# Two norms evicted in another sequence, and three slab halves and two copies moved in their engines' queues

## The chip, the cores and the metric

One core of one Trainium2 chip runs the whole program. The time is the device time of one execution in microseconds (us); the median of several executions is the time of a kernel. The engines are TensorE (PE in the profile; its weight loads are PEld), VectorE (DVE), ScalarE (ACT), GpSimd (POOL) and SyncE (SP), which here only issues the loads of weights. Each engine takes its own instructions in the order in which they are written; engines wait for one another on semaphores.

## The reference

All is fp32, for T = 256 tokens of width D = 1024. Two transformer blocks follow each other. The first, cut to its steps:

```
h = h + 0.5 * swiglu(rms_norm(h), w_in, w_out)                       # ffn1
... attention of two kinds, gated:  h = h + merged @ w_out           # slabs wout0..3
h = h + 0.5 * swiglu(rms_norm(h), ffn2_w_in, ffn2_w_out)             # norm "n3", stage ffn2
gate = sigmoid(rms_norm(h) @ w_ple_gate)                             # norm "n4", slabs pgate0..3
h = h + gate * (p @ w_ple_proj)                                      # embedding gate; slabs pproj0, pproj1
```

The second block, cut in the same way:

```
u = rmsnorm(h)                                                       # norm "n5"
q, k, v, iq, ik, iw, z, xbc, dt, g1, g2 = split(u @ w_in)            # slabs q0..3, k, v, iq0, iq1, ik_dt, xbc0.., g0..
score = sum over index heads of relu(iq . ik) * iw                   # indexer
keys  = the 64 highest scores of each token                          # top-k
o = softmax attention of 16 heads (4 kv heads) over these keys       # attention loop
y = SSD over the causal convolution (4 taps) of xbc                  # conv runs beside the loop
h = h + gated merge of o and y @ wo                                  # slabs wo0..3
h = h + hierarchical MoE(rmsnorm(h)), 32 experts, 2 of a group       # norm "n6", router, moe
```

## The kernel before

The 256 tokens are two tiles of 128, and D is 8 chunks of 128 (KD). TensorE keeps fp32's precision by splitting each operand: the high half is a copy that ScalarE rounds to fp32r (`whi` of weights in `split_hi`, L502 and L526; `Uh` of activations, L649), the low half is the rest, which VectorE subtracts (`wlo`, L518 and L531; `Ul`, L658). Each product is three matmuls (`mm3`, L574 to L576): high by high, high by low, low by high.

Weights arrive as slabs of 1 MB (2048 columns of 128 partitions), in two halves of 512 KB, through three slots. SyncE loads slab i when the low halves of slab i-3 are done, ScalarE makes its high halves when PE has used slab i-3 (`slab_used`), VectorE its low halves when the high ones are there, and PE waits for `lo_done`. `hi_upto(name)` and `lo_upto(name)` (L536, L548) write, at the place where they stand, the split of all slabs through the second one after the name: `lo_upto("g1")` makes the low halves of xbc5, `lo_upto("xbc0")` those of xbc2, `lo_upto("pgate3")` those of q1. The order of slabs around the change is pproj0 and 1, pgate0 to 3, q0 to 3, k, v, iq0, iq1, ik_dt, xbc0 to 3, g0, g1, xbc4 to 11, g2 and on.

A norm of one tile (n3, n4, n5, n6) has these steps: ScalarE's square with a sum (`act_square`, L639), GpSimd's inverse root in two steps (`pool_rsqrt`, L717), VectorE's scaling into xn (`dve_scaled`, L651), eight transposes on PE into two banks, even and odd chunks (`pe_turn`, L661), eight evictions of ScalarE with the gain (`act_turned`, L644; chunk c waits for the low half of chunk c-2), and eight of VectorE for the low half (`dve_turned`, L655). Then PE multiplies chunk by chunk. `tokens_by_pairs` (L684) is PE's code for products with the activations as weights and two slabs at a time: in the first slab it takes chunk k of both tiles, then chunk k+1; in the pair's rest tile after tile. `made(t)` names the stage whose count each chunk waits for. It serves wout, pgate and wo. The norm that follows is turned for tile 0 in the midst of the last slab (`in_last`).

No planner orders the work: sequence and counts are written out by hand, one stream for each engine. The streams at the places of the change:

- n3, ScalarE (L1629 to L1636): square and eight evictions of tile 0, square of tile 1, two copies of the embedding projection (`ple_proj_out(0)`, L1624), evictions of tile 1. VectorE has these in `add_and_turn` (L2042): sums of pairs into X, the scaling of tile 0, low halves of the next slab, and at the end `half_lo(last, 1)` (L2056) before `dve_scaled(nm, 1)` (L2057). The same function serves n6, after wo.
- n4, ScalarE (L1639 to L1643): two squares, eight evictions of tile 0, two copies of the projection (`ple_proj_out(1)`), eight of tile 1; VectorE's low halves of tile 0 and then tile 1 (L2063, L2064). PE's first pgate slab takes the chunks of both tiles alternately.
- n5, ScalarE (L1655 to L1664): four evictions of tile 0, the last gate, four evictions, the square of tile 1, its evictions. VectorE (L2080 to L2088): `ple_add(3)` (the sum that the square needs), chunks 4 to 7, q1's low halves, the scaling of tile 1.
- Top-k (L2117 to L2119): xbc2's low halves, then the copy of the turned index key (IKT) out of its bank, on which the index scores of PE rest; then eight index sums (L2128), the rounds that take out maxima (L2143 to L2169), and the mask SELB.
- Attention loop: nine passes over q, two heads each. ScalarE (L1755): exponentials, copies of turned probabilities (L1749), copies for the convolution (L1706), high halves. VectorE (L2194): for each of two heads two maxima under the mask (L2179), then low halves, sums' reciprocals and the convolution (`conv`, L2138, six steps each). In the pass q = 0 it has `conv(2)`, `conv(3)` and then `lo_upto("g1")` (L2208). PE (L2738): scores of two heads (L2709, L2710), one xbc or g slab, transposes (L2716), values.
- n6, PE: eight idle matmuls (`idle_turns`, L754, on zeros) stand ahead of the transposes of its tile 1.

## Time and profile before

| | us |
|---|---|
| median of 3 runs | 1339.22 (1338.91 to 1340.22) |
| the profiled execution | 1341.35 |
| its span | 1339.5 |

| engine | busy us | share of the span | instructions |
|---|---|---|---|
| PE | 1298.7 | 97% | 9022 |
| PEld | 1186.3 | 89% | 9022 |
| DVE | 942.8 | 70% | 1369 |
| ACT | 769.6 | 57% | 1153 |
| POOL | 212.8 | 16% | 165 |

The profile is of one execution, and its times count from the start of the span. Busy times of engines overlap, so they don't add up to the span; a busy PE is not PE at its peak, as its ends are modelled and its clock is granted in two levels, 1.2 and 2.4 GHz (a granted clock of 0.50 and 1.00 in the rows). The DMA queues moved 263.44 MB at a mean of 197 GB/s. A releaser (`<-DVE sb_wlo L518`) is the instruction whose semaphore ended a wait.

### The profile page before, as it was taken

The numbers are of one execution on the slowest core, as the hardware profiler recorded it, in microseconds if no ns is written. First come the engines' busy times: TensorE is split into PE (matmuls) and PEld (weight loads), VectorE is DVE, ScalarE is ACT, GpSimd is POOL, SyncE is SP. The second block draws the span as 40 slices with busy tenths as digits, with TensorE's granted clock in tenths as the row PEclk, the third lists the DMA queues.
The fourth block names the chain that finished last, engine by engine and source line by source line (L and its number), as shares of the span: only waits on it lengthen the run. The fifth ranks groups of instructions, "written<-read, shape, count | busy, mean of one in ns | idle before, by whom it ended". The sixth has DMA issues, their size and how long they took to land.

```text
span 1339.5 us, 23084 instructions
## 1 busy us (share of the span) xinstructions
PE 1298.7 (97%) x9022; PEld 1186.3 (89%) x9022; DVE 942.8 (70%) x1369; ACT 769.6 (57%) x1153; POOL 212.8 (16%) x165
## 2 busy tenths in 40 slices
PE   8999999999998999999998999999999999999998
PEld 8999979888998999989998999989998788787876
DVE  6555575486567555566598785765766899999996
ACT  5334446565546333355655777436644777787774
POOL 1222220030001222220301442510002000202020
PEclk9999999999999999999999999999998999999999
DMA  9665644522445655544454444324555599999991
GB/s 314 218 195 192 195 146 162 188 95 96 134 142 166 211 189 192 185 139 153 144 164 126 150 142 144 99 92 158 167 182 191 213 404 368 341 373 338 372 344 43
DMA packets 73943, 263.44 MB, mean 197 GB/s; under 512 B 8320, under 2 KB 9600, under 8 KB 73728
## 3 DMA queue, kind: packets, MB, share of 16 engines
q1 hardware_dynamic: 72864, 260.39, 56.8%
q10 hardware_dynamic: 992, 1.86, 0.5%
q8 instruction: 58, 0.95, 0.3%
q14 instruction: 29, 0.24, 0.1%
HBM read 261.17 MB, written 1.05 MB: 196 GB/s over the span
## 4 chain that ended last, share of the span: by engine, by line
PE 73%; DVE 8%; ACT 3%; issue 1%; POOL 0%; DVEq 0%; ACTq 0%
PE bank L574 22%; PE bank L576 21%; PE bank L575 21%; DVE sb_wlo L531 4%; PE bank L2832 1%; PE bank L2807 1%; DVE sb_wlo L518 1%; ACT sb_Uh L649 1%; PE bank L666 1%; PE bank L2889 1%; PE bank L754 1%; PE bank L2716 0%; ACT sb_whi L526 0%; PE bank L2725 0%; PE bank L919 0%
## 5 line engine op out<-in xcount | busy, mean ns | idle before, releaser
L518 DVE TENSOR_TENSOR sb_wlo<-sb_raw,sb_whi 128x1024 fp32r<-128x1024 f32 (+2 forms) x304 | 384.9, 1310 | 159.7 <-ACT sb_whi L502 159.5
L502 ACT ACTIVATE sb_whi<-sb_raw 128x1024 fp32r<-128x1024 f32 (+3 forms) x308 | 302.3, 1033 | 216.9 <-PE bank L576 209.7
L574 PE MATMUL bank<-sb_Uh,sb_whi 128*128 128x256 f32 x1216 | 342.2, 281 | 9.1 <-DVE sb_wlo L518 5.5
L575 PE MATMUL bank<-sb_Ul,sb_whi 128*128 128x256 f32 x1216 | 337.2, 277 | 0.0
L576 PE MATMUL bank<-sb_Uh,sb_wlo 128*128 128x256 f32 x1216 | 337.2, 277 | 0.0
L574 PEld LDWEIGHTS bank<-sb_Uh,sb_whi 128*128 128x128 f32 x1216 | 230.0, 189 | 15.7 <-DVE sb_wlo L518 6.5
L575 PEld LDWEIGHTS bank<-sb_Ul,sb_whi 128*128 128x128 f32 x1216 | 230.2, 189 | 1.1 <-issue 0.2
L576 PEld LDWEIGHTS bank<-sb_Uh,sb_wlo 128*128 128x128 f32 x1216 | 230.2, 189 | 0.0
L574 PE MATMUL bank<-sb_whi,sb_Uh 128*128 128x256 f32 (+3 forms) x560 | 162.3, 290 | 6.7 <-DVE sb_Ul L658 5.3
L575 PE MATMUL bank<-sb_wlo,sb_Uh 128*128 128x256 f32 (+3 forms) x560 | 159.7, 285 | 0.0
L576 PE MATMUL bank<-sb_whi,sb_Ul 128*128 128x256 f32 (+3 forms) x560 | 159.5, 285 | 0.0
L574 PE MATMUL bank<-sb_whi,sb_hh 128*128 128x512 f32 x288 | 114.1, 396 | 4.0 <-DVE sb_hl L1040 4.0
L574 PEld LDWEIGHTS bank<-sb_whi,sb_Uh 128*128 128x128 f32 x560 | 107.6, 192 | 8.5 <-issue 3.6
L576 PE MATMUL bank<-sb_whi,sb_hl 128*128 128x512 f32 x288 | 112.5, 391 | 0.0
L575 PE MATMUL bank<-sb_wlo,sb_hh 128*128 128x512 f32 x288 | 112.4, 390 | 0.0
L575 PEld LDWEIGHTS bank<-sb_wlo,sb_Uh 128*128 128x128 f32 x560 | 107.8, 193 | 0.0
L576 PEld LDWEIGHTS bank<-sb_whi,sb_Ul 128*128 128x128 f32 x560 | 107.8, 192 | 0.0
L574 PE MATMUL bank<-sb_whi,sb_SUh 128*128 128x512 f32 x256 | 103.1, 403 | 0.7 <-DVE sb_wlo L531 0.7
L576 PE MATMUL bank<-sb_whi,sb_SUl 128*128 128x512 f32 x256 | 100.8, 394 | 0.0
L575 PE MATMUL bank<-sb_wlo,sb_SUh 128*128 128x512 f32 x256 | 100.5, 393 | 0.0
L531 DVE TENSOR_TENSOR sb_wlo<-sb_raw,sb_whi 128x1024 fp32r<-128x1024 f32 x74 | 88.6, 1219 | 6.4 <-ACT sb_whi L526 6.2
L526 ACT ACTIVATE sb_whi<-sb_raw 128x1024 fp32r<-128x1024 f32 x76 | 78.6, 1056 | 23.7 <-PE bank L576 23.7
(409 smaller groups left out, 2255.4 us busy)
## 6 DMA issues: line engine op xcount, KB each, us to landing
sb_raw<-in_slabs SPq DMA_DIRECT2D x162, 512.0 KB, 4.5
sb_raw<-in_ffn_in SPq DMA_DIRECT2D x88, 512.0 KB, 4.6
sb_raw<-in_moe_in SPq DMA_DIRECT2D x50, 512.0 KB, 5.8
sb_raw<-in_ffn_out SPq DMA_DIRECT2D x44, 512.0 KB, 4.0
sb_raw<-in_moe_out SPq DMA_DIRECT2D x26, 512.0 KB, 5.9
sb_deep_free<-in_moe_in SPq DMA_DIRECT2D x16, 512.0 KB, 5.6
sb_deep_uh<-in_moe_in SPq DMA_DIRECT2D x16, 512.0 KB, 5.4
sb_deep_ul<-in_moe_in SPq DMA_DIRECT2D x16, 512.0 KB, 6.0
```

Source lines behind the costliest of these rows:

```text
L502: nc.scalar.activation(whi[:, i % NSLOT, c], raw[:, i % NSLOT, c], ACT.Copy).then_inc(S("hi_done"), 1)
L518: nc.vector.tensor_tensor(wlo[:, i % NSLOT, c], raw[:, i % NSLOT, c], whi[:, i % NSLOT, c].bitcast(F32), ALU.subtract).then_inc(S("lo_done ...
L526: act.activation(whi[:, i % NSLOT, c], buffers[buffer_of[i]][:, c], ACT.Copy).then_inc(S("hi_done"), 1)
L531: dve.tensor_tensor(wlo[:, i % NSLOT, c], buffers[buffer_of[i]][:, c], whi[:, i % NSLOT, c].bitcast(F32), ALU.subtract).then_inc(S("lo_don ...
L574: pe.matmul(o, lh, rh, start=start, stop=False, skip_group_check=True)
L575: pe.matmul(o, lh, rl, start=False, stop=False, skip_group_check=True)
L576: return pe.matmul(o, ll, rh, start=False, stop=stop, skip_group_check=True)
L649: act.activation(Uh[:, c, tile_cols(t)], turn_out(nm, t, c), ACT.Copy, scale=gcol(gain, c)).then_inc(S(nm + "_hi"), 1)
L666: last = pe.transpose(turn_out(nm, t, c), xn[:, t, c * P:(c + 1) * P], ident)
L754: pe.matmul(bank[b][:, :], zero[:, 0:P], zero[:, :], start=True, stop=True, skip_group_check=True)
L2807: last = pe.matmul(bank[n % 4][:, h * P:(h + 1) * P], col, const("upto"), start=h == 0, stop=True, skip_group_check=True)
L2832: last = pe.matmul(bank[4 + v % 2][:, h * SP:(h + 1) * SP], EM(2 * v + h // 4)[:, h % 4 * P:(h % 4 + 1) * P], Xd[:, v % 2, h * SP:(h + 1) ...
```

## The change

Seven edits, in five stages; the arithmetic of every result stays the same.

1. n4: ScalarE's evictions and VectorE's low halves go by pairs of chunks, tile 0's chunks 0 and 1, tile 1's 0 and 1, tile 0's 2 and 3, and so on (`act_turned_pairs`, `dve_turned_pairs`); the two copies of the embedding projection come after all sixteen. PE's waits count in that order (`in_pairs`).
2. n3, ScalarE: the square of tile 1 stands between the evictions 5 and 6 of tile 0.
3. `add_and_turn` (n3 and n6), VectorE: the scaling of tile 1 stands ahead of the second low half of the slab.
4. n5, ScalarE: the square of tile 1 stands between the evictions 5 and 6 of tile 0.
5. Top-k, VectorE: the IKT copy stands ahead of xbc2's low halves.
6. Attention loop, VectorE: xbc5's low halves (`lo_upto("g1")`) stand after the instruction that makes SELB, ahead of the wait for it, no longer after `conv(3)`.
7. `made` takes the chunk and gives a stage and a count; for wout and wo these are the counts of before, for pgate those of the new order.

```diff
--- before.py
+++ after.py
@@ -648,6 +648,29 @@
                     act.wait_ge(*reach(nm + "_lo", KD * t + c - 1))
                 act.activation(Uh[:, c, tile_cols(t)], turn_out(nm, t, c), ACT.Copy, scale=gcol(gain, c)).then_inc(S(nm + "_hi"), 1)
 
+        def pairs_of_chunks():
+
+            return [(t, range(c, c + 2)) for c in range(0, KD, 2) for t in range(NT)]
+
+        def in_pairs(t, c):
+
+            return 2 * NT * (c // 2) + 2 * t + c % 2 + 1
+
+        def act_turned_pairs(nm, gain):
+            for t, chunks in pairs_of_chunks():
+                for c in chunks:
+                    act.wait_ge(*reach(nm + "_tr", 2 * t + c % 2 + 1))
+                    if c >= 2:
+                        act.wait_ge(*reach(nm + "_lo", in_pairs(t, c - 2)))
+                    act.activation(Uh[:, c, tile_cols(t)], turn_out(nm, t, c), ACT.Copy, scale=gcol(gain, c)).then_inc(S(nm + "_hi"), 1)
+
+        def dve_turned_pairs(nm, gain):
+            for t, chunks in pairs_of_chunks():
+                for c in chunks:
+                    dve.wait_ge(*reach(nm + "_hi", in_pairs(t, c)))
+                    dve.scalar_tensor_tensor(Ul[:, c, tile_cols(t)], turn_out(nm, t, c), gcol(gain, c),
+                                             Uh[:, c, tile_cols(t)].bitcast(F32), ALU.mult, ALU.subtract).then_inc(S(nm + "_lo"), 1)
+
         def dve_scaled(nm, t):
             dve.wait_ge(*reach(nm + "_r", t + 1))
             dve.tensor_scalar(xn[:, t], X[:, t], stat("norm", 4)[:, 2 + t:3 + t], None, ALU.mult).then_inc(S(nm + "_xn"), 1)
@@ -661,7 +684,8 @@
         def pe_turn(nm, t):
             pe.wait_ge(*reach(nm + "_xn", t + 1))
             for odd in range(2):
-                claim(turn_banks[nm][2 * t + odd], nm + "_lo", KD * t + KD - 1 + odd)
+                last_read = in_pairs(t, KD - 2 + odd) if nm == "n4" else KD * t + KD - 1 + odd
+                claim(turn_banks[nm][2 * t + odd], nm + "_lo", last_read)
                 for c in range(odd, KD, 2):
                     last = pe.transpose(turn_out(nm, t, c), xn[:, t, c * P:(c + 1) * P], ident)
                 last.then_inc(S(nm + "_tr"), 1)
@@ -694,8 +718,7 @@
                         if k in (0, KD // 2):
                             pe.wait_ge(*reach("lo_done", 2 * s0 + (2 if k else 1)))
                         for t in range(NT):
-                            stage, base, step = made(t)
-                            pe.wait_ge(*reach(stage, base + k // step + 1))
+                            pe.wait_ge(*reach(*made(t, k)))
                             last = mm3(bank[b[t]][:, 0:256], Uh[:, k, tile_cols(t)], Ul[:, k, tile_cols(t)], wh[:, k], wl[:, k],
                                        k == 0, k == KD - 1)
                     last.then_inc(S("slab_used"), 1)
@@ -1629,8 +1652,9 @@
             hi_upto("wout2")
             act_square("n3", 0, ("x2", 3))
             hi_upto("wout3")
-            act_turned("n3", 0, "ffn2_norm")
+            act_turned("n3", 0, "ffn2_norm", range(0, 6))
             act_square("n3", 1, ("x2", 4))
+            act_turned("n3", 0, "ffn2_norm", range(6, KD))
             ple_proj_out(0)
             act_turned("n3", 1, "ffn2_norm")
             act.preload_act_table(ACT.Silu)
@@ -1638,9 +1662,8 @@
             act.preload_act_table(ACT.Sigmoid)
             for t in range(NT):
                 act_square("n4", t, ("ffn2_x", 2 * t + 2))
-            act_turned("n4", 0, "ple_norm")
+            act_turned_pairs("n4", "ple_norm")
             ple_proj_out(1)
-            act_turned("n4", 1, "ple_norm")
             pgates = [f"pgate{c}" for c in range(4)]
 
             def ple_gate(n):
@@ -1658,8 +1681,9 @@
             hi_upto("pgate3")
             act_turned("n5", 0, "attn_norm_2", range(0, 4))
             ple_gate(3)
-            act_turned("n5", 0, "attn_norm_2", range(4, KD))
+            act_turned("n5", 0, "attn_norm_2", range(4, 6))
             act_square("n5", 1, ("x4", 4))
+            act_turned("n5", 0, "attn_norm_2", range(6, KD))
             act_turned("n5", 1, "attn_norm_2")
             act.preload_act_table_set("natural_log_exp_and_others")
             tok = lambda b, n, at=0: bank[b].rearrange("p (t n) -> p t n", t=NT)[:, :, at:at + n]
@@ -2052,16 +2076,15 @@
                 dve_turned(nm, 0, gain, range(0, 4))
                 add_pair(names, tile_done, 3, done)
                 dve_turned(nm, 0, gain, range(4, KD))
+                dve_scaled(nm, 1)
                 half_lo(last, 1)
-                dve_scaled(nm, 1)
                 dve_turned(nm, 1, gain)
 
             add_and_turn([f"wout{i}" for i in range(4)], "t_x2", "x2", "n3", "ffn2_norm")
             dve_ffn("ffn2", NF)
             dve_scaled("n4", 0)
             dve_scaled("n4", 1)
-            for t in range(NT):
-                dve_turned("n4", t, "ple_norm")
+            dve_turned_pairs("n4", "ple_norm")
 
             def ple_add(n):
                 dve.wait_ge(*reach("pg", n + 1))
@@ -2114,9 +2137,9 @@
             dve_rope("ik", ik4, 1, 0, R2, cos2, sin2)
             dve.wait_ge(*reach("ik_turn", 6))
             dve.tensor_copy(IKd[:], IKW[:, :, 0:HD].unsqueeze(2).to_broadcast([P, NT, 2, HD])).then_inc(S("ikd"), 1)
-            lo_upto("xbc0")
             dve.wait_ge(*reach("ikt_tr", 1))
             dve.tensor_copy(IKT[:], bank[ikt_bank][:, 0:T]).then_inc(S("ikt_ev"), 1)
+            lo_upto("xbc0")
             for h in range(IH):
                 dve.wait_ge(*reach("ix_r", h + 1))
                 for t, (lo, hi) in enumerate(((0, P), (P, 3 * P))):
@@ -2167,6 +2190,7 @@
                     lo_upto(("xbc1", "xbc2", "xbc3", "g0")[r // 2])
             dve.wait_ge(*reach("topk_taken", 2 * (TOPK // 8)))
             dve.tensor_scalar(SELB[:], SCO, TAKEN / 2, LOW, ALU.is_gt, ALU.mult).then_inc(S("selb"), 1)
+            lo_upto("g1")
             dve.wait_ge(*reach("selb", 1))
 
             mx, nmx, sm, rs = (stat(f"att_{k}", 32) for k in range(4))
@@ -2205,7 +2229,6 @@
                 if q == 0:
                     conv(2)
                     conv(3)
-                    lo_upto("g1")
                 else:
                     conv(3 + q)
             lo_upto("g2")
@@ -2624,7 +2647,7 @@
                     last = token_tile(slab_of[f"pproj{half}"], 4 + t, t, OMh, OMl, 2, 512)
                 last.then_inc(S("slab_used"), 1)
 
-            tokens_by_pairs([f"wout{i}" for i in range(4)], (0, 1, 2, 3), "x2", lambda t: ("mg_lo", 0, 2), "t_x2",
+            tokens_by_pairs([f"wout{i}" for i in range(4)], (0, 1, 2, 3), "x2", lambda t, k: ("mg_lo", k // 2 + 1), "t_x2",
                             (4, lambda: pe_turn("n3", 0)))
             pe.wait_ge(*reach("p_lo", 1))
             ple_proj(0)
@@ -2634,7 +2657,7 @@
             ple_proj(1)
             for t in range(NT):
                 pe_turn("n4", t)
-            tokens_by_pairs([f"pgate{c}" for c in range(4)], pg_bank, "pg", lambda t: ("n4_lo", KD * t, 1), "t_x4",
+            tokens_by_pairs([f"pgate{c}" for c in range(4)], pg_bank, "pg", lambda t, k: ("n4_lo", in_pairs(t, k)), "t_x4",
                             (6, lambda: pe_turn("n5", 0)))
 
             for t in range(NT):
@@ -2856,7 +2879,7 @@
                         pe.wait_ge(*reach("yt_lo", 16))
                     s_ = need(f"ws{q}{k}")
                     by_feature(s_, 4 + q, YTh, YTl, KD, 256, k0=KD * k, start=k == 0, stop=k == 1).then_inc(S("slab_used"), 1)
-            tokens_by_pairs([f"wo{i}" for i in range(4)], (0, 1, 2, 3), "x5", lambda t: ("m2_lo", 0, 2), "t_x5",
+            tokens_by_pairs([f"wo{i}" for i in range(4)], (0, 1, 2, 3), "x5", lambda t, k: ("m2_lo", k // 2 + 1), "t_x5",
                             (4, lambda: pe_turn("n6", 0)))
             need("router")
             claim(0, "oh", 1)
```

## Rows read from the trace of the kernel before

**Rows 1.** The page, the chain that ended last: share of the span by engine.
```profile
PE 73%; DVE 8%; ACT 3%; issue 1%; POOL 0%; DVEq 0%; ACTq 0%
```

**Rows 2.** Waits of PE: waiter, releaser; us in total, times, the longest.
```profile
PE bank L574 <- DVE sb_wlo L518: 6.9, 4, 3.9
```

**Rows 3.** Timeline, PE: start, us, instruction, [idle before <- releaser]; 722 to 750.
```profile
735.84 0.58 PE L574 MATMUL bank<-sb_Uh,sb_whi 128*128 128x256 f32 x1 [3.94 <-DVE sb_wlo L518]
...
745.80 0.50 PE L2709 MATMUL bank<-sb_KT,sb_QT 64*128 64x128 f32 x4
```

**Rows 4.** Timeline, DVE, 723 to 736.
```profile
725.48 0.29 DVE L2179 CUSTOM_DVE_ANT_0 sb_aw<-bank,sb_SELB 128x128 f32<-128x128 f32 x1 [2.10 <-PE bank L2710]
...
728.35 5.16 DVE L2138 SCALAR_TENSOR_TENSOR sb_XC<-sb_sgh,sb_G,sb_XC 128x255 f32<-128x255 f32 x12
...
733.43 2.35 DVE L518 TENSOR_TENSOR sb_wlo<-sb_raw,sb_whi 128x1024 fp32r<-128x1024 f32 x2
```

**Rows 5.** Timeline, ACT, 721 to 743.
```profile
721.27 1.99 ACT L502 ACTIVATE sb_whi<-sb_raw 128x1024 fp32r<-128x1024 f32 x2
...
731.24 0.60 ACT L1706 ACTIVATE sb_sgh<-bank 128x512 f32<-128x512 f32 x1 [1.11 <-DVE sb_XC L2138]
...
739.33 1.99 ACT L502 ACTIVATE sb_whi<-sb_raw 128x1024 fp32r<-128x1024 f32 x2
...
742.00 0.87 ACT L1749 ACTIVATE sb_aw<-bank 128x384 f32<-128x384 f32 x2 [0.68 <-PE bank L2716]
```

**Rows 6.** Timeline, ACT, 594 to 610.
```profile
594.70 3.34 ACT L649 ACTIVATE sb_Uh<-bank,sb_G 128x128 fp32r<-128x128 f32 x8 [1.36 <-PE bank L666]
...
597.95 1.08 ACT L1627 ACTIVATE sb_GT<-bank 128x512 f32<-128x512 f32 x2
...
602.25 3.89 ACT L502 ACTIVATE sb_whi<-sb_raw 128x1024 fp32r<-128x1024 f32 x4
...
607.85 2.01 ACT L502 ACTIVATE sb_whi<-sb_raw 128x1024 fp32r<-128x1024 f32 x2 [1.70 <-PE bank L576]
```

**Rows 7.** Timeline, PE, around 599.
```profile
599.72 0.58 PE L574 MATMUL bank<-sb_whi,sb_Uh 128*128 128x256 f32 x1 [3.16 <-DVE sb_Ul L658]
```

**Rows 8.** Windows: stretch, us, PE PEld DVE ACT POOL (instructions), PEclk, DMA, GB/s.
```profile
375.00:385.00 10.00, 8.33 (x58) 8.36 (x59) 8.40 (x12) 4.05 (x6) 0.00 (x0) 0.83 0.38 114
405.00:410.00 5.00, 2.51 (x19) 1.87 (x18) 2.89 (x6) 3.15 (x9) 1.01 (x2) 1.00 0.33 105
600.00:605.00 5.00, 5.00 (x24) 5.00 (x25) 3.50 (x8) 4.28 (x9) 0.00 (x0) 0.50 0.02 5
615.00:620.00 5.00, 5.00 (x44) 5.00 (x43) 4.23 (x6) 2.18 (x3) 0.00 (x0) 1.00 0.38 134
```

**Rows 9.** Timeline, PE, around 376 and around 407.
```profile
376.67 1.09 PE L2618 MATMUL bank<-sb_C,sb_aw 128*128 128x128 f32 x4 [2.12 <-DVE sb_GT L2024]
...
407.54 1.09 PE L666 MATMUL bank<-sb_C,sb_xn 128*128 128x128 f32 x8 [2.03 <-DVE sb_xn L653]
```

**Rows 10.** Timeline, DVE and ACT, n3.
```profile
402.82 0.68 DVE L2040 TENSOR_TENSOR sb_X<-sb_X,bank 128x512 f32<-128x512 f32 x1
...
404.38 1.05 ACT L642 ACTIVATE sb_xn<-sb_X 128x1024 f32<-128x1024 f32 x1
```

**Rows 11.** Timeline, ACT and PE, n5.
```profile
629.00 0.63 ACT L649 ACTIVATE sb_Uh<-bank,sb_G 128x128 fp32r<-128x128 f32 x2 [1.29 <-DVE sb_Ul L658]
...
631.29 0.36 PE L574 MATMUL bank<-sb_whi,sb_Uh 128*128 128x256 f32 x1 [0.50 <-DVE sb_wlo L518]
```

**Rows 12.** Timeline, DVE, the first index sums.
```profile
692.14 0.75 DVE L2128 SCALAR_TENSOR_TENSOR sb_aw<-sb_aw,sb_st,sb_C 128x128 f32<-128x128 f32 x2 [1.55 <-ACT sb_aw L1724]
```

**Rows 13.** Instructions of line 653, the scaling: min/median/max ns, first to last.
```profile
L653 DVE TENSOR_SCALAR sb_xn<-sb_X,sb_st x12: 745/754/2866, 6.4 to 1019.9; 128x1024 f32<-128x1024 f32 x12
```

**Rows 14.** Timeline, PE, n6.
```profile
1018.66 3.50 PE L754 MATMUL bank<-sb_zero 128*128 128x512 f32 x8
...
1022.78 1.09 PE L666 MATMUL bank<-sb_C,sb_xn 128*128 128x128 f32 x8 [0.62 <-DVE sb_xn L653]
```

## The prediction

> **What bounds the kernel.** I read the page's chain first, then TensorE's waits, then the timeline at each wait, engine by engine. In the chain 73% of the span is PE, 8% DVE, 3% ACT [rows 1]: a step off PE's path is free until PE stands still for it. PE waits little, but in a few places and long: four waits on low halves sum to 6.9 us, one of 3.9 us [rows 2]. Around them one looks for what was queued ahead of the awaited instruction, and for TensorE's granted clock: the same matmul takes twice as long at 1.2 GHz as at 2.4. The seven edits fall into five stages. Times are of the profiled execution: 1339.5 us of span plus 1.85 around it, 2.1 us above the median of the runs, 1339.22; I take the sum off that median.
>
> **Attention loop (the low halves of xbc5), a gain.** After the scores of heads 2 and 3, PE waits 3.94 us for them, until 735.84 [rows 3]. VectorE makes them at 733.43, behind twelve convolution steps of 5.16 us from 728.35, although it had idled 2.10 us before 725.48 [rows 4]. The edit puts them into that idle time. They need ScalarE's high halves, done at 721.27 + 1.99 = 723.26 [rows 5], so they run from 723.4 to 725.7: the first maximum, and all that is queued behind this wait (maxima, sums, convolution), is 0.2 us late; PE waits for none of that yet. The convolution ends at 733.7 and the second pair's maxima start there, not at 735.7: 2.0 sooner.
> PE may then start xbc5 when ScalarE has copied its bank out: 731.24 + 0.60 + 0.2 = 732.05 [rows 5]. At the full clock 44 matmuls fill 5 us [rows 8], 0.114 each: 24 of them are 2.8 us, six transposes some 0.8, 24 more 2.8: 738.5. Now ScalarE is late: its exponentials, conv copies and high halves follow the second pair's maxima, so all come 2.0 sooner; the high halves end at 739.33 + 1.99 - 2.0 = 739.3 and the two turned copies (0.87) at 740.2 [rows 5]. With the second head's values, by estimate 0.4 (four matmuls), PE begins the next pass at 740.7, where it was at 745.80 [rows 3]: **-5.1 us**. It is more than the wait, as the clock had fallen in it. From then on I estimate 8.1 us a pass for PE (48 matmuls at 0.114, and 2.6 of scores, transposes and values) against some 7 for ScalarE (1.99 of high halves, 0.60 and 0.87 of copies [rows 5], and by estimate 3.5 of exponentials and conv copies). Bounds: -2.0 if only VectorE's 2.0 counts, -6.0 if ScalarE is no limit.
>
> **Embedding gate (n4 chunk by chunk of both tiles), a gain that may be given back.** Now eight evictions of tile 0 run from 594.70 (3.34 us, 0.417 each), then two copies of the embedding projection (1.08), then tile 1; its first chunk comes so late that PE waits 3.16 us until 599.72 [rows 6, 7], and then works at the half clock [rows 8]: the first slab ends only at 607.8, where ScalarE's high halves are released [rows 6]. In turn, evictions 3 to 16 start from 595.8 (by estimate: the second tile's transposes end the short wait there), the last at 595.8 + 13 x 0.417 = 601.2; its low half is done 0.8 later, at 602.0 (an evicted chunk takes VectorE about what it takes ScalarE), and PE's last six matmuls (0.114 each [rows 8]) end at 602.7. The next wait: ScalarE first makes the two copies, now behind all 16, of 0.54 each, until 602.7 [rows 6]; it needs no copy for pgate1's first high half (3.89 / 4 = 0.97 [rows 6]), but that stands behind them in its queue: 603.7. The low half takes 2.35 / 2 = 1.18 [rows 4]: 604.9, and a hand-over more is 605.05. PE idles 2.1 us and starts the second slab at 605.05, not 607.8: -2.7 at the full clock.
> Whether the clock falls in that new idle time is open. It fell about an idle time of 2.12 us [rows 8, 9], and did not about one of 2.03 [rows 8, 9]; 2.1 lies nearer to the first, and PE's work just before has small holes. About the first, ten microseconds have a mean clock of 0.83: (1 - 0.83) x 10 / 0.5 = 3.4 us at the half clock [rows 8], which lose 1.7. About this very spot all of 600 to 605 was at the half clock [rows 8], with 24 matmuls instead of 44. I take one such fall, **-1.0**; bounds -2.7 (no fall) and +0.7 (two of them on end). The Trainium skill (TensorE: Matmul & The Clock Gate, section "What's actually happening") says that the moment at which the clock changes shifts from run to run; no row here shows that, and by it the forecast and rival A would change places between executions.
>
> **n3 (square of tile 1 ahead of two evictions, its scaling ahead of a low half), a gain.** The square needs VectorE's last sum, 402.82 + 0.68 = 403.50, and begins at 404.38, behind the two evictions [rows 10]. It gains 0.85; the low half (1.2) leaves the way of the scaling, which waits for GpSimd's root anyway. PE stands 2.03 us before these transposes [rows 9], and the chain goes on over the evictions into ffn2: **-0.9**, bounds -0.6 and -1.1 (0.25 to either side for the GpSimd steps between, an estimate). The two evictions and the low half come later; nobody asks for them before PE reaches tile 1's chunk 4.
>
> **n5 (square ahead of evictions 6 and 7 only), a loss.** ScalarE idles 1.29 us before those two [rows 11], as both they and the square wait for VectorE's ple_add(3). The square takes 1.05 [rows 10] but may begin before the eighth transpose ends, so I put the two evictions 0.8 later, an estimate. VectorE's queue is in order: chunks 6 and 7, q1's low halves, only then tile 1's scaling. PE already waits 0.50 for q1's low half [rows 11], now 0.7 more, as 0.1 of the 0.8 is slack. The earlier square gains nothing, because its scaling stands behind those low halves: **+0.7**, bounds 0 to +1.0.
>
> **Top-k stage (IKT copied ahead of xbc2's low halves).** The copy comes earlier, the low halves (2.35 [rows 4]) after it. VectorE idled 1.55 before 692.14 [rows 12]; now the low halves end in that time, and the index sums can start 0.2 sooner, by the little that the copy lets PE begin earlier. PE's last index matmuls wait for these through ScalarE: **-0.2**, bounds -0.7 and +0.3.
>
> **n6 (scaling ahead of moe's second low half).** The scaling took 2.87 us [rows 13] beside GpSimd's split of the next slab, as against 0.75 in the median of the twelve; that split needs the low half, so it now starts after the scaling. VectorE is done 2.1 us sooner. But PE, in order, first runs eight idle matmuls from 1018.66 for 3.50, at the half clock, and then waited only 0.62 [rows 14]: **-0.6**, bounds 0 and -2.0. The Trainium skill (SBUF — State Buffer, section "Who interferes with whom") says that such a VectorE instruction and GpSimd's hold the shared port in turn and the later one blocks fully; the 2.87 agrees, and by that rule alone one would book 2.1.
>
> The changed waits of wout and wo name the same counts as before. No DMA is moved; SyncE's loads wait for low halves, which come later in n3, n5, n6 and the top-k stage, at most by the 2.35 of one slab [rows 4]; I found no wait of ScalarE for a load near these stages. Without that cover ScalarE would be late by as much, some 2 us.
>
> **Sum.** -5.1 - 1.0 - 0.9 + 0.7 - 0.2 - 0.6 = -7.1: 1339.22 - 7.1 = **1332.1**, and 1334.2 for a profiled execution.
>
> **Rivals.**
> A: no fall of the clock in the gate: 1.7 less, 1330.4. For it speaks the 2.03 us without a fall; against it the holes before the gap. Chance 0.28.
> B: ScalarE paces the attention loop beyond the first pass, because the lead over it is used up: the gain is VectorE's 2.0, so 1339.22 - 7.1 + 3.1 = 1335.2. For it: my own working has PE wait 1.1 us for ScalarE. Against: some 7 us of its work in 8.1. Chance 0.14.
> C, slower: in every pass of the attention loop PE stands about 1 us before the values, among 64-column matmuls, and its clock falls each time; 3.4 us at the half clock cost 1.7 a pass. From five passes on the gain of 7.1 is gone; with eight it is 13.6, 1345.7. For it: falls also about short waits between small matmuls; against: from the second pass on ScalarE is ahead. Chance 0.07.
> D: no net change, as other stretches at the half clock come to lie otherwise and take back the gain (four further falls of 1.7 do; near the router's idle matmuls PE was at the half clock [rows 14]): 1339. Chance 0.10.
>
> **How the numbers follow.** The forecast has 0.41. Two tenths are to be left out: C, D and the far sides of A and B; with the rest of n6's -2.0 below A and one more fall of the clock above B the range is 1328.5 to 1336.9. No change is within 0.2%, 1336.5 to 1341.9, about what a measurement of this kernel tells apart: D, 0.10. Slower: C, 0.07. Faster: forecast, A and B, 0.83.
>
> **What would show it.** Right: no PE wait over 1 us for low halves near xbc5, a full clock there, about 5 us less between the first scores and the last pass's values; PE's first gate slab over some 5 us sooner, then a wait of about 2 us for pgate1's low half; a longer wait for q1's low half; n6's scaling 0.75 long, yet its transposes only 0.6 sooner. Wrong: a new wait of VectorE for xbc5's high half before the first maximum, PE waiting for turned copies in each pass, or a half clock in new places.

## The result, and the profile after

The changed kernel takes 1326.99 us (median of 4 runs, 1325.75 to 1328.95) against 1339.07 (1338.54 to 1340.22): 0.9911 of the time before, 95% interval 0.9893 to 0.9928, so 12.1 us less. The forecast was 7.1 less, with a range that ended at 1328.5: the sign is right, the time lies 1.5 us below the range. In what follows a fall is a stretch in which TensorE's granted clock is 0.50 and not 1.00.

The page's first part and its chain after (span 1325.8 us; the execution took 1327.57):

```profile
span 1325.8 us, 23084 instructions
PE 1290.6 (97%) x9022; PEld 1178.2 (89%) x9022; DVE 939.7 (71%) x1369; ACT 768.1 (58%) x1153; POOL 210.3 (16%) x165
...
PE 71%; DVE 9%; ACT 3%; issue 2%; POOL 0%; DVEq 0%; ACTq 0%
```

Every engine does as many instructions as before, yet PE is busy 8.1 us less: matmuls at the half clock count as long ones, and there are fewer of them. The chain is still PE's ([rows 1]). PE's waits after:

```profile
PE bank L574 <- DVE sb_wlo L518: 3.5, 4, 1.6
```

In [rows 2] that group had 6.9 us, the longest 3.9, which was in the attention loop. That one is gone.

**Attention loop.** PE, ScalarE and VectorE after; the three rows of PE answer to [rows 3]:

```profile
725.26 0.50 PE L2732 MATMUL bank<-sb_KT,sb_QT 64*128 64x128 f32 x4
726.45 0.36 PE L574 MATMUL bank<-sb_Uh,sb_whi 128*128 128x256 f32 x1 [0.25 <-ACT sb_sgh L1730]
734.03 0.71 PE L2748 MATMUL bank<-sb_aw,sb_V 128*64 128x256 f32 x3 [1.14 <-ACT sb_aw L1773]
735.11 0.50 PE L2732 MATMUL bank<-sb_KT,sb_QT 64*128 64x128 f32 x4
```

```profile
717.61 2.35 DVE L518 TENSOR_TENSOR sb_wlo<-sb_raw,sb_whi 128x1024 fp32r<-128x1024 f32 x2
719.88 0.28 DVE L2203 CUSTOM_DVE_ANT_0 sb_aw<-bank,sb_SELB 128x128 f32<-128x128 f32 x1
```

The low halves run in the gap ahead of the first maximum ([rows 4]), which follows at once: no new wait for the high half. PE waits 0.25 us for ScalarE's copy, then 1.14 for the turned copies, and stands at the next scores 9.85 us after the first ones, where it took 14.83.

**Embedding gate.** ScalarE after, against [rows 6], and PE's windows, against the row 600 to 605 of [rows 8]:

```profile
592.17 0.80 ACT L665 ACTIVATE sb_Uh<-bank,sb_G 128x128 fp32r<-128x128 f32 x2 [1.36 <-PE bank L690]
593.26 4.00 ACT L665 ACTIVATE sb_Uh<-bank,sb_G 128x128 fp32r<-128x128 f32 x14 [0.29 <-PE bank L690]
597.16 1.07 ACT L1650 ACTIVATE sb_GT<-bank 128x512 f32<-128x512 f32 x2
```

```profile
600.00:605.00 5.00, 4.50 (x37) 4.50 (x38) 5.00 (x6) 3.92 (x5) 0.00 (x0) 1.00 0.58 186
624.00:627.00 3.00, 2.70 (x13) 2.44 (x13) 2.60 (x3) 0.00 (x0) 0.00 (x0) 0.51 0.36 83
```

The fourteen evictions take 4.00 us, 0.286 each; in tile-by-tile order eight took 3.34, 0.417 each. The window that was at the half clock before is at the full one, with 37 matmuls instead of 24. PE waits once in it, 0.77 us, for pgate1's low half. The last window is n5's: there the granted clock has fallen, at three short waits of PE. In the timeline after, the first line is the gate's wait and the three others are n5's:

```profile
600.50 0.39 PE L574 MATMUL bank<-sb_whi,sb_Uh 128*128 128x256 f32 x1 [0.77 <-DVE sb_wlo L518]
...
622.00 0.36 PE L574 MATMUL bank<-sb_whi,sb_Uh 128*128 128x256 f32 x1 [1.28 <-DVE sb_Ul L681]
623.47 0.39 PE L574 MATMUL bank<-sb_whi,sb_Uh 128*128 128x256 f32 x1 [0.53 <-DVE sb_Ul L681]
624.95 0.55 PE L574 MATMUL bank<-sb_whi,sb_Uh 128*128 128x256 f32 x1 [0.30 <-DVE sb_wlo L518]
```

**n3 and n6.** The scaling's row after, and PE at the second transposes of n3 and n6:

```profile
L676 DVE TENSOR_SCALAR sb_xn<-sb_X,sb_st x12: 744/753/754, 6.3 to 1007.3; 128x1024 f32<-128x1024 f32 x12
```

```profile
405.00 1.09 PE L690 MATMUL bank<-sb_C,sb_xn 128*128 128x128 f32 x8 [0.94 <-DVE sb_xn L676]
...
1006.14 3.59 PE L777 MATMUL bank<-sb_zero 128*128 128x512 f32 x8
1009.52 1.16 PE L690 MATMUL bank<-sb_C,sb_xn 128*128 128x128 f32 x8
```

The one scaling of 2866 ns of [rows 13] is gone; n3's wait fell from 2.03 ([rows 9]) to 0.94; in n6 PE no longer waits, but its eight idle matmuls still take 3.59 at the half clock ([rows 14]).

**Stage by stage.** PE runs the same matmuls in the same order in all kernels that only reorder other engines, so the time between two of them can be compared. Each column is the time from the start of one matmul to that of another, the same two in all rows, in us: n3, tile 0's transposes to tile 1's; gate, n4's transposes to pgate1's first matmul; n5, tile 0's transposes to 100 matmuls on; topk, the index transposes to the next slab; loop, the two rows of [rows 3] with the scores (730.97 and 745.80 before); "to n6", from there to n6's transposes, which no edit touches; n6, tile 0's transposes to tile 1's; router, from there to 189 matmuls on, untouched too.

```
kernel               n3   gate     n5   topk   loop    to n6     n6  router
before             7.30  13.58  14.82   9.04  14.83   267.56   9.42   42.27
before_again       7.31  11.14  14.83   9.04  14.30   265.92   9.40   43.22
after              6.22   8.97  16.59   8.73   9.84   265.91   8.50   41.14
after_again        6.21   8.97  16.54   8.73   9.76   265.87   8.50   41.10
gate_only          7.30   8.97  14.83   9.06  13.66   265.85   9.40   41.00
gate_only_again    7.31   8.98  14.83   9.07  13.62   265.89   9.42   42.38
gate_two_deep      6.22  10.96  15.47   8.73   9.83   265.89   8.62   41.00
loop_only          7.30  12.64  14.83   9.07   9.83   265.92   9.41   42.38
all_but_n5         6.22   8.98  14.82   8.73   9.85   269.06   7.06   41.20
gate_and_loop      7.30   8.97  14.83   9.05   9.85   265.90   9.40   41.00
best               6.22   8.03  14.84   8.73   9.76   265.87   8.63   40.95
best_again         6.22   8.04  14.83   8.73   9.76   269.00   7.05   43.73
```

From before to after: -1.08, -4.61, +1.77, -0.31, -4.99, -0.92 in the edited stages, -10.1 together; -1.65 and -1.13 in the untouched ones; -0.8 in all the rest; -13.7 of span. Forecast for the edited ones: -0.9, -1.0, +0.7, -0.2, -5.1, -0.6.

### The profile page after: what moved, and what is told of

The parts are those of the page before. It is cut to its first block, busy times and chain, and to the rows that moved or that the text cites. A ratio compares the mean times of both kernels' runs of the same rounds, so it can differ in the third digit from the quotient of the medians.

```text
span 1325.8 us, 23084 instructions
## 1 busy us (share of the span) xinstructions
PE 1290.6 (97%) x9022; PEld 1178.2 (89%) x9022; DVE 939.7 (71%) x1369; ACT 768.1 (58%) x1153; POOL 210.3 (16%) x165
## 4 chain that ended last, share of the span: by engine, by line
PE 71%; DVE 9%; ACT 3%; issue 2%; POOL 0%; DVEq 0%; ACTq 0%
PE bank L574 21%; PE bank L576 20%; PE bank L575 20%; DVE sb_wlo L531 3%; DVE sb_wlo L518 2%; PE bank L2830 1%; PE bank L2855 1%; PE bank L690 1%; ACT sb_whi L502 1%; ACT sb_Uh L649 1%; PE bank L2912 1%; PE bank L2748 0%; ACT sb_whi L526 0%; DVE sb_XC L2161 0%; PE bank L942 0%
```

## The experiments

Times of several executions; kernels of one group ran on one chip, beside the kernel before, and the ratio is to that.

**First group: another profile of before, the gate, its depth, the loop.**

before_again, no edit:

> The kernel before, unchanged, for a second profile. Of the 13.7 us by which the span of after is shorter than that of before, about 4.3 us lie in stretches that no edit touches: near 376, 899 and 1028 us the first profile of before was at the half clock and the profile of after was not. Theory S (the falls scatter from execution to execution): the second profile shows another set of places, the time stays at 1339 within 0.2%, and the gain outside the edits is partly chance. Theory P (they belong to the position in time of each stretch and return in each execution): the same three places are at the half clock again.

Measured: 1340.39 us (1335.09 to 1344.38, 12 runs), ratio 1.0001 [0.998, 1.0021]. Theory S holds: of the three places only the one near 1028 us has a counterpart. Its window row in the gate, where the kernel before was at 0.50 with 24 matmuls ([rows 8]):

```profile
600.00:605.00 5.00, 5.00 (x44) 5.00 (x43) 3.89 (x7) 4.50 (x8) 0.00 (x0) 1.00 0.11 14
```

PE's wait there is the same 3.16 us as in [rows 7] (598.58 after it), with no fall behind it. So the gate of the kernel before takes 13.58 or 11.14 us by the execution, and one profile shows one of them. The wait (3.15 to 3.17 us) stands in five profiles of kernels with the old gate and nothing put into it: the clock fell at it for 6.8 us in one (before), for 3.4 in two (loop_only, norms_only) and not at all in two (before_again, topk_only). The executions tell the same by their mean granted clock: 1335.09 us at 0.991, 1344.38 at 0.982.

gate_only:

```diff
 # before, with this alone (ScalarE; VectorE and PE's counts likewise)
-            act_turned("n4", 0, "ple_norm")
+            act_turned_pairs("n4", "ple_norm")
             ple_proj_out(1)
-            act_turned("n4", 1, "ple_norm")
```

> The kernel before with the embedding gate's part alone (n4 in turn, copies of the projection after all sixteen). My working of the prediction gave -1.0 (bounds -2.7 and +0.7), with evictions 0.417 us apart. Theory D (depth): in turn an eviction no longer waits for the low half two evictions back but for one four back, so sixteen come 0.29 apart, the wait for pgate1's low half is under 1 us and the clock does not fall there: about -4.5 between the first transposes of n4 and pgate1's first matmul, 1334.5 in all. Rival (chance): the gain seen in after came from how the clock happened to lie; then it is about -1 to -2.7 here.

Measured: 1332.3 us (6 runs), 0.9941 [0.9917, 0.9964], -7.9 us. The stage is 8.97, as in after: -4.61 against the one profile of before, -2.17 against the other. Theory D has its spacing and its short wait; the total is more than either theory gave.

gate_two_deep:

```diff
 # after, in act_turned_pairs
-                    if c >= 2:
-                        act.wait_ge(*reach(nm + "_lo", in_pairs(t, c - 2)))
+                    if in_pairs(t, c) > 2:
+                        act.wait_ge(*reach(nm + "_lo", in_pairs(t, c) - 2))
```

> The changed kernel, but each eviction of n4 waits for the low half two evictions back in the new order, as in the order of before, instead of four back. Theory D: the evictions go back to about 0.42 apart, the last is about 2 us later, PE has holes in the first pgate slab and the forecast's wait of about 2 us for pgate1's low half appears; the time is 1.5 to 4 us above after's 1327.0, the upper end if the clock falls. Rival (the depth is not what gave the gain): spacing and time stay within 0.5 us of after's.

Measured: 1329.9 us (6 runs), 0.9925 [0.9901, 0.9948]. ScalarE and then PE of this kernel:

```profile
593.13 5.03 ACT L665 ACTIVATE sb_Uh<-bank,sb_G 128x128 fp32r<-128x128 f32 x12 [0.30 <-PE bank L690]
598.49 0.62 ACT L665 ACTIVATE sb_Uh<-bank,sb_G 128x128 fp32r<-128x128 f32 x2 [0.33 <-DVE sb_Ul L671]
```

```profile
602.35 0.39 PE L574 MATMUL bank<-sb_whi,sb_Uh 128*128 128x256 f32 x1 [1.70 <-DVE sb_wlo L518]
...
626.81 0.36 PE L574 MATMUL bank<-sb_whi,sb_Uh 128*128 128x256 f32 x1 [0.51 <-DVE sb_wlo L518]
```

5.03 / 12 is 0.419 again, and pgate1's low half is waited for 1.70. The stage takes 10.96, where the prediction's bound without a fall comes to 13.58 - 2.7 = 10.9: that working fits this kernel, not the changed one. The hand-over alone is worth 10.96 - 8.97 = 2.0 us, and the rival is out by the spacing and the stage. The clock did not fall here either, behind 1.70 us; this is one profile, of the fastest of the six executions. (The last line is n5's wait for q1's low half.)

loop_only:

```diff
             dve.tensor_scalar(SELB[:], SCO, TAKEN / 2, LOW, ALU.is_gt, ALU.mult).then_inc(S("selb"), 1)
+            lo_upto("g1")
...
                     conv(3)
-                    lo_upto("g1")
```

> The kernel before with the attention loop's edit alone (xbc5's low halves right after SELB is issued). Prediction: -5.1, so about 1334.0, with PE's next pass 5.1 us sooner after the first scores and no clock fall there. Rival B: only VectorE's 2.0 count, 1337. Rival (the gain needs the later stretches to move): more than 6, as falls of the clock further on vanish too, about 1332.

Measured: 1334.85 us (12 runs), 0.9961 [0.9943, 0.9978], -5.2. The stage is 9.83, as in after. The prediction holds. Rival B's 2.0 us (a ratio of 0.9985) lies outside the interval, and the stage rules it out too. The rival of more than 6 lies inside the interval; in this profile the later stages are no shorter for it (265.92 up to n6, as in before_again).

**Second group: the changed kernel again, and the small parts.**

after_again, no edit:

> The changed kernel, unchanged, for a second profile and its time beside the kernels of this study. Falls of the clock that no edit explains came and went between two profiles of the kernel before (near 376 and 899 us in the first alone), so theory S (scatter) expects one or two other places at the half clock here and single executions some 3 to 6 us apart; the median stays 11 to 14 us under the kernel before. The rival (the first measurement lay low by chance) expects 7 to 10 us.

Measured: 1327.54 us (1327.28 to 1329.71, 5 runs), 0.9908 [0.989, 0.9927]. The gain stands. The scatter does not: the executions of the changed kernel lie within 2.4 us here, those of the kernel before within 9.6 (1335.74 to 1345.3), and both its profiles fell at the same four places (266, 624, 1006 and 1044 us). Theory S was right for the kernel before; for this one these two profiles speak against it, and the third one (below) has its first fall at 197 us and the others at the same places.

all_but_n5:

```diff
 # after
-            act_turned("n5", 0, "attn_norm_2", range(4, 6))
+            act_turned("n5", 0, "attn_norm_2", range(4, KD))
             act_square("n5", 1, ("x4", 4))
-            act_turned("n5", 0, "attn_norm_2", range(6, KD))
```

> The changed kernel with the n5 edit undone (square of tile 1 behind evictions 6 and 7 again). My forecast: the edit costs 0.7 (wait for q1's low half), so -0.7; the profile of after also has a fall of the clock at 624 us right behind that wait, so theory D+clock expects -0.7 to -2.0 against after_again. Rival (the earlier square pays by the earlier scaling of tile 1): up to +0.4.

Measured: 1326.7 us (6 runs), 0.9906 [0.9888, 0.9924]: not told apart by time. By stage n5 is 14.82 again, 1.77 less, but a fall near 885 us, in a stage that nothing touches, takes 3.1 back (269.06 for 265.9). The fall near 1006 is missing in turn: n6's idle matmuls run at the full clock and n6 takes 7.06, 1.44 less. Its two windows in n5 and near 885:

```profile
620.00:625.00 5.00, 3.77 (x29) 3.62 (x30) 4.32 (x8) 1.67 (x4) 1.85 (x2) 1.00 0.19 37
885.00:890.00 5.00, 4.94 (x20) 4.18 (x21) 0.77 (x3) 0.00 (x0) 0.00 (x0) 0.57 0.01 3
```

norms_only (before with the n3 square and add_and_turn's order):

> The kernel before with the n3 square and the order of add_and_turn (n3 and n6) alone. Forecast -0.9 and -0.6, so -1.5 in the places, by the trace 1.0 before n3's second transposes and 0.8 before n6's; the time 1 to 2 under the kernel before. Rival (n6's transposes sooner also keep the clock up at the router, where the profile of after is 1.8 shorter near 1020 to 1030 us): 3 to 4 under.

Measured: 1337.41 us (12 runs), 0.9981 [0.9969, 0.9993], -2.5. Its n3 stage is 6.21 and its n6 stage 8.00, 1.1 and 1.4 less than before. The interval (0.9 to 4.2 us) does not exclude the rival's 3 to 4; in the profile the rival is out, as the router takes 44.27, longer than before's.

topk_only (before with the IKT copy ahead):

> The kernel before with the IKT copy ahead of xbc2's low halves alone. Forecast -0.2 (bounds -0.7 and +0.3); the traces of before and after differ by -0.9 at the first index scores and +0.6 behind them, so -0.3. By time alone it should be the kernel before's within 0.2%; a difference above that would be falls of the clock elsewhere and no work of this edit.

Measured: 1336.57 us (12 runs), 0.9983 [0.9967, 0.9998]; the stage is 8.73, -0.31. The time alone would say 0.3 to 4.4 us; the stage's 0.3 is all that can be put down to the edit.

**Third group: the gate's total, the clock by itself, the copies, a better version.**

gate_only_again, as gate_only:

> The kernel before with the gate's part alone, once more, on another chip. The first time gave 0.9941 of the kernel before (-7.9 us, six executions), where its own stage is 2.1 (against a profile of before without a fall of the clock there) to 4.5 us shorter (with one). Theory S (the rest came from falls elsewhere that scatter): the ratio comes to lie nearer to 0.997 (-4) this time. Rival (the gate's wait feeds falls further on, each time): again below 0.9950.

Measured: 1333.01 us (9 runs), 0.9951 [0.9933, 0.9968], -6.6. Between the two theories. The interval (4.3 to 9.0 us) holds the stage's 4.6 against the first profile of before, not the 2.2 against the second. In both profiles of this kernel the attention loop is at 13.6 instead of 14.3 to 14.8: the half clock at its wait lasts 3.4 us instead of 6.8, though the edit is 130 us ahead of it.

before_gate_filled:

```diff
 # before, in tokens_by_pairs
                         for t in range(NT):
+                            if done == "pg" and (k, t) == (0, 1):
+                                idle_turns(12, b[t])
```

> The kernel before, with twelve idle matmuls on zeros (about 2.6 us at the full clock) on PE ahead of tile 1's first chunk, in the wait of 3.16 us that the gate's part removes. The wait is still there, but PE is busy in most of it. Theory (the clock falls because PE stands still there): the stage stays at the full clock, PE's first gate matmuls 0.12 apart instead of 0.21; against executions with the fall 2.4 sooner, in the mean -1 to -2.5 us. Rival (a fall there has to do with the load of the small matmuls, or nothing to do with the wait): half clock at the place in the profile again, time as before within 0.2%, or up to 0.5 later if the idle matmuls overrun.

Measured: 1337.91 us (12 runs), 0.9982 [0.9965, 0.9998], -2.4. In its profile the stage is at the full clock:

```profile
600.00:605.00 5.00, 5.00 (x44) 5.00 (x43) 4.41 (x6) 5.00 (x7) 0.00 (x0) 1.00 0.27 80
```

One profile cannot show this, as before_again had no fall there either, and the interval just excludes no change, but not the rival's 0.2%. before_both_filled, below, tells them apart better, in the attention loop.

gate_copies_between (after with the two copies behind eight of the sixteen evictions):

> The changed kernel, but the two copies of the embedding projection stand after eight of the sixteen evictions of n4, not behind all. The prediction put the wait for pgate1's low half down to the copies standing ahead of its high half; the copies cost ScalarE the same 1.08 in either place. Expected: the second half of the evictions 1.08 later, a wait of PE of up to 1 us for chunk 4 instead of the 0.77 for pgate1, the time within 0.5 us of after_again. Rival (the place of the copies is what gave the gain, not the sequence of the evictions): 2 us or more above.

Measured: 1327.18 us (6 runs), 0.9912 [0.9888, 0.9936]. PE waits 0.43 for pgate1's low half instead of 0.77 and comes to it at the same point of the stage as in after (to 0.02 us), as the second half of the evictions is later. The rival is out: the sequence of the evictions gave the gain, not the place of the copies.

best:

```diff
 # after, without the n5 edit, and
+            hi_upto("pgate1", -2)
             ple_proj_out(1)
```

> The changed kernel without the n5 edit and with pgate1's high halves ahead of the two copies of the embedding projection on ScalarE. PE's wait of 0.77 for pgate1's low half should go, as that low half can start 1.08 sooner; with the 0.7 of the n5 edit that is about -1.5 against after_again (1327.5), 1326 in all. Rival: the copies then end 1.94 later and something waits for them (ple_add does), or the clock takes it back: 1327 or more.

Measured: 1325.25 us (1324.34 to 1325.62, 6 runs), 0.9893 [0.987, 0.9917]. The gate takes 8.03, and PE waits nowhere in it for longer than 0.2.

**Fourth group: how much is the clock, and whether the parts add up.**

before_both_filled (before_gate_filled, and in PE's attention loop):

```diff
+                if q == 1:
+                    claim(xbc_bank(5), "xb_ev", 16)
+                    idle_turns(16, xbc_bank(5))
                 need(side_slab)
```

> The kernel before with idle matmuls on zeros in both waits: twelve in the gate (as before) and sixteen (3.5 us at the full clock) ahead of xbc5's slab in the attention loop. Both waits end when they did, but PE is not still in them. Theory (the clock is a term of its own beside the wait): the loop's stage is 2.5 to 3 us shorter without any gain in the wait, the profile has no half clock near 730 us, and the time is 4 to 6 us under the kernel before, 2 to 3.5 under before_gate_filled. Rival (the gain of 5 in the loop is the waiting alone): as before_gate_filled, 0.9982.

Measured: 1334.32 us (12 runs), 0.9967 [0.9954, 0.9981], -4.4 (2.5 to 6.2), by the ratios some 2 below before_gate_filled, with intervals that overlap. Its window behind the wait, at 0.50 and 19 matmuls in the kernel before:

```profile
735.00:740.00 5.00, 5.00 (x46) 4.24 (x45) 3.16 (x14) 3.17 (x8) 3.12 (x4) 1.00 0.51 179
```

The first matmul of xbc5 starts 4.95 us after the scores, as in before_again, so the wait is no shorter; the loop takes 12.15 where before_again took 14.30. In all seven profiles with the loop's old order and nothing put into the wait the clock fell there (3.4 or 6.8 us), here it did not. The half clock at a wait is a term beside the wait, and the two together are worth 4.4 of the 12 us.

after_n5_filled:

```diff
 # after: bank 1 claimed with bank 0, and for q0's first tile
+                                      (4, lambda: idle_turns(5, 1)) if (t, i) == (0, 0) else None
```

> The changed kernel with five idle matmuls (1.1 us) on PE ahead of chunk 4 of q0's first tile, in the wait of 1.28 us. In three of the four profiles with the n5 edit and without a late gate the clock fell at 623 to 625 us, and in none without the edit. Theory (the short waits of 1.28, 0.53 and 0.30 add up to the fall): no fall there, -1.0 in the stage, 0.5 to 1 in the time. Rival (the fall hangs on the later waits alone): the fall stays, time as after_again within 0.2%.

Measured: 1329.45 us (1328.92 to 1330.95, 6 runs), 0.9933 [0.9916, 0.995]: 1.9 above after_again's 1327.54 by the medians, though the intervals of the ratios overlap. The fall at 624 is gone, and one near 885 has come:

```profile
620.00:625.00 5.00, 3.95 (x28) 3.27 (x27) 4.05 (x8) 1.66 (x4) 0.74 (x2) 1.00 0.16 25
885.00:890.00 5.00, 4.77 (x17) 3.74 (x17) 0.87 (x2) 0.00 (x0) 0.00 (x0) 0.50 0.01 3
```

The theory was right on the stage (15.41, 1.2 less) and wrong on the time; neither it nor its rival had a loss further on (270.48 up to n6, 4.6 more).

best_n5_filled:

> The best version so far (the changed kernel without the n5 edit, pgate1's high halves first) with the same five idle matmuls. Theory: it has no fall at 624 to give back, so within 0.2% of best, 1325.3. Rival: the matmuls overrun the wait and cost up to 0.3, or save a fall in some executions, up to -1.

Measured: 1325.02 us (6 runs), 0.9901 [0.9883, 0.9919]: the same as best, as its theory said.

gate_and_loop (before with these two parts):

> The kernel before with the gate's and the loop's parts together, none of the others. Alone they measured -7.9 and -6.6 (gate, two chips) and -5.2 (loop). If they add up: -11.8 to -13, all that after has, and norms, top-k and n5 together give nothing. Rival (the gate alone also takes part of the loop's half clock away, 3.4 us instead of 6.8 there in both of its profiles, so that the two share 1.7): -9.5 to -11.

Measured: 1327.01 us (1326.85 to 1330.44, 6 runs), 0.9921 [0.9902, 0.9939], -10.6 by the ratio (8.2 to 13.1) and -12.2 by the medians. That does not tell the sum of the two from the rival's 9.5 to 11. By time the two are not told apart from the whole change; the other parts give -1.08, +1.77, -0.31 and -0.92 in their stages, -0.5 together.

**Fifth group: the better version beside the changed one.**

> The changed kernel once more, beside best_again on one chip, which the two have not shared so far: 0.9908 to 0.9911 of the kernel before as measured twice, with a fall of the clock at 624 us again if it belongs to the n5 edit (two of two profiles so far).

> The changed kernel without the n5 edit and with pgate1's high halves ahead of the two copies. By stages 0.8 (no wait for pgate1) and 0.7 to 1.7 (n5) are saved: 1.5 to 2.5 under after_third. Rival (the saving is given back by a fall of the clock elsewhere, as after_n5_filled showed near 885 us): within 0.7 of after_third.

Measured: after_third 1327.75 us (1327.18 to 1328.32, 5 runs), 0.9918 [0.9896, 0.9939]; best_again 1325.86 (1323.54 to 1329.73, 6 runs), 0.9903 [0.9881, 0.9926]. The median is 1.9 lower, as expected, but the intervals overlap, and the profiled execution is its slowest: its stages to n6 and at the router are 3.1 and 2.8 longer than best's. So best is the faster one by its stages (0.94 in the gate, 1.7 in n5) and by its medians (1325.25, 1325.86, and 1325.02 with the idle matmuls, against 1326.99, 1327.54 and 1327.75 of the changed kernel), not by an interval; and its executions scatter more.

## Why the prediction was wrong, and where it was right

**Attention loop, right to 0.4 us in its terms.** Forecast: next scores 9.7 us after the first (740.7 less 730.97), a wait of 1.1 for the turned copies, -5.1. Measured 9.84, 1.14 and -4.99; against the second profile of before it is -4.46, as the loop took 14.30 there. Two small misses cancel: the turned copies end 0.2 sooner than worked out, and from their end to the next scores it takes 0.85 and not 0.5. Rivals B and C are out: the passes that follow have no wait of that size ("to n6" is the same 265.9 with and without the edit).

**Embedding gate, the step that failed.** Two of its terms were wrong, each by about 2 us. The first is "the last at 595.8 + 13 x 0.417": the price of one eviction was taken from a stretch whose pace was not ScalarE's own but that of a hand-over. In the old order an eviction waits for VectorE's low half two evictions back; by pairs, the one awaited lies four back, and the evictions come 0.286 apart. That is 1.7 us over thirteen, and pgate1's wait is 0.77 instead of 2.1. With the hand-over put back (gate_two_deep) the stage is 10.96, without it 8.97, so the term measures 2.0. The second is the fall of 1.7 that was booked behind the wait for pgate1. It came in none of the thirteen profiles with evictions by pairs, gate_two_deep's among them, where the wait is 1.70 us. The two idle times by which it was judged, 2.12 and 2.03 us, came from one execution: the wait of 2.1 near 375 us stands in all twenty profiles, and the clock fell at it in two (before and best); the one of 2.03 stands in nine, and the clock fell at it in one (gate_only_again). Together: -4.6 in place of -1.0, outside bounds of -2.7 to +0.7, as both of their ends used 0.417. Rival A had no fall, with this same spacing. The base has its share too: against the second profile of before, which has no fall in the gate, the gain is 2.17, and nearly all of it (2.0) is the hand-over. In the working, 602.7 to 605.05 is 2.35 us of idle time and not 2.1.

**n5, the sign and the size of the wait right, its place wrong, the clock missed.** Forecast +0.7, by a longer wait for q1's low half. gate_two_deep, which has the edit and no fall, takes 14.83 + 0.64; but PE waits 0.51 for q1's low half there, as before (0.50, [rows 11]). The new wait is one of 0.51 to 0.53 for VectorE's low half of chunk 6, which follows its later eviction; it holds PE up, so that q1's wait does not grow. In the three profiles of the changed kernel and in gate_copies_between a fall comes on top, 1.1 more in the changed one; no profile without the edit has it. It was weighed for the gate and not here, where the edit adds a third wait to two.

**n3, top-k, n6.** -1.08, -0.31 and -0.92 against -0.9, -0.2 and -0.6: each within its bounds. In n6 the scaling is 0.75 us when GpSimd's split comes after it. The Trainium skill (SBUF — State Buffer, section "Who interferes with whom") says that whichever of the two engines issues first has the shared port pair for its whole instruction and the other blocks; the trace agrees, with 2.87 us for a scaling that began 0.07 behind the split and 0.75 for one ahead of it. But the 2.1 of difference is not the stage's 0.92: PE's idle matmuls at the half clock hide the rest. In all_but_n5 and best_again, where they ran at the full clock (1.9 us and not 3.4), the stage is 7.05 to 7.06, some 2.35 less than before.

**What was in no term.** The sum went over the edited stages, and took the clock elsewhere as fixed. By the profiles the edited stages gain 10.1, 3.0 more than forecast, and the rest of the gain lies outside them: between the profiles of before and after all that is not edited is 3.6 shorter. The falls near 376, 899 and 1028 us are missing after, and the second profile of before partly lacks them too. Rival D thought of falls that move, but only of such as take gain back. Measured in all executions, the granted clock is 0.987 in the mean for before_again and 0.994 for after_again: (1 - 0.987) x 1338 = 17 us of full-clock time not granted, against 8. This counts time in which PE stood still, so it is an upper end; before_both_filled gives a lower one, 4.4 of the 12 us (2.5 to 6.2) for two of the places. One profile had to serve as base although falls in it differ between executions: by the second one the edited stages gain 7.2, and the forecast would have looked right by errors that cancel (gate -2.17 for -1.0, n5 +1.76 for +0.7). The range's lower end does not come out of its own terms either: 1330.4 less the rest of n6's 2.0 is 1329.0, not 1328.5. The measured time lies below both.

**What stays open.** The router took 42.3 to 44.3 in all seven profiles with the old gate, those with idle matmuls in it too (43.36 in before_gate_filled, 42.40 in before_both_filled), and 41.0 to 41.2 in eleven of thirteen with the new one, 400 us behind it and with the same work. So it is not the gate's own fall that makes the router longer; what does is not shown. And near 885 to 899 us all twenty profiles have the same wait of PE, 1.45 us before the same matmul, in code that no edit touches: the clock fell at it, for 3.4 to 10.2 us, in five (before, all_but_n5, best_again, after_n5_filled, before_both_filled). Three of these have lost n5's fall, but best, best_n5_filled, gate_and_loop and gate_two_deep have neither fall, so it is not shown that the one moved there. That any shift in time moves later work against the moments at which the clock may change would fit both; no run here shows it. The Trainium skill (TensorE: Matmul & The Clock Gate, section "What's actually happening") says that these moments don't start with the kernel and that the transition varies. For the kernel before the runs agree: the same code was at the half clock at 599 us in one profile and not in the other; for the changed one they agree less, as three of its falls lie at the same places in all its profiles, and the first lies at 266, 266 and 197 us.

## What to carry to other kernels

In a chain of two engines the spacing of an instruction can be the price of the hand-over and not of the engine: before multiplying it, see which wait sets the spacing and whether the new order keeps it. A wait of the matrix engine costs itself and, in some executions, a stretch of half clock too. Whether that comes cannot be read from one profile: take two or three profiles of the kernel before as the base, count in how many of them the clock fell at a wait, and compare stage lengths between the same two matmuls rather than spans. A stage's gain is not the program's: after_n5_filled gained 1.2 us in its stage and lost 4.6 in another that it does not touch.

## What the runs showed of the hardware

Executions of one and the same kernel on one chip lay between 1335.09 and 1344.38 us, in step with their granted clock (0.991 to 0.982), while stages without a fall repeated to some 0.1 us in all profiles. The same wait of PE before the same matmul went with the half clock in some executions and not in others: 1.45 us in five of twenty profiles, 2.1 us in two of twenty, some 3.16 us (the gate) in three of five, 3.9 to 4.0 us (the attention loop) in seven of seven. Twenty-eight idle matmuls on zeros, put into the last two of these waits without shortening them, gave 4.4 us (2.5 to 6.2).
